# Sample pages laid out as four consecutive rows to a partition, a woven dilated pair, and later copies of new rows

## Chip, cores and metric

The kernel runs on one core of a Trainium2 chip. The metric is the device time of one execution in microseconds (us). One execution of each kernel is also recorded by the hardware profiler; its span (first to last instruction) is a little shorter than the time that is measured around it.

## What is computed

One layer of a hybrid decoder step. 1024 prompt rows and 8 samples with 8 new rows each go through one in-projection, two attention branches (a dilated window branch and a stick-breaking branch), a gated merge, an output projection and a gated convolutional FFN. The part that matters here is the attention of the samples: each reads a window buffer of three caches, and, for the stick-breaking branch, 4096 past positions, which lie in 32 pages of 128 positions that a page table names. Cut to what is touched:

```python
# dilated branch: three groups (window, dilation), combined by their softmax denominators
DILATED_GROUPS = ((128, 1), (512, 4), (2048, 16))
s = jnp.einsum('bqhd,bqjhd->bhqj', q, kg) * (HEAD_DIM ** -0.5)
lse = jax.nn.logsumexp(s, axis=-1)
p = jnp.exp(s - lse[..., None])
o = jnp.einsum('bhqj,bqjhd->bqhd', p, vg)
...
w = jax.nn.softmax(jnp.stack(lses, axis=0), axis=0)      # over the three groups
o = jnp.einsum('gbqh,gbqhd->bqhd', w, jnp.stack(outs, axis=0))

# stick-breaking branch: strictly causal, suffix sums over the positions
z = jnp.einsum('bqhd,blhd->bhql', q, k) * (HEAD_DIM ** -0.5) + sb_bias
log_1m = jnp.where(mask, jax.nn.log_sigmoid(-z), 0.0)
suffix = lax.cumsum(log_1m, axis=3, reverse=True) - log_1m
a = jnp.where(mask, jnp.exp(jax.nn.log_sigmoid(z) + suffix), 0.0)
o = jnp.einsum('bhql,blhd->bqhd', a, v)
```

A row of a page holds the keys and values of four heads of 64: 512 floats, 2 KB. A page of 128 rows is 256 KB in one piece of memory.

## The kernel before

The kernel is a row of stages with a barrier between them. Their places in the profiled span: `front_stage` (in-projection; names `fr_`) to about 518 us; `prompt_dilated_stage` (`pd_`) to about 661; `prompt_stick_stage` (`ps_`) to about 798; `sample_stage` (`sm_`, with `pg_` for buffers it shares with the stage before) to about 1105; `tail_stage` (`tl_`: gate merge, output projection, ConvFFN) to the end. In each stage the order on every engine is written out by hand; semaphores tie the engines together.

**Sample stage.** It runs 24 steps k. Steps with k % 3 < 2 are stick steps: each takes 16 pages, half of one sample's past (4.19 MB). Steps with k % 3 == 2 are window steps on the caches of one sample (3.41 MB). `load_pages` (L1054) loads for step k. SP's queue takes the page groups 0 and 1, POOL's takes 2 and 3, four pages a group. The load of step k waits for `v_done` of step k-4, since there are four half buffers (`SLOTS`). Before, the four pages of a group are a device loop (L1065): each pass reads the page number, then issues one DMA (L1067) that puts the page's 128 rows on 128 partitions, 2 KB on each. Steps 0 and 1 are loaded in the stage before, by the same function.

In a step, PE turns the keys: for each two pages four transposes (L1439) into `tbank`, which ACT (L1172) and DVE (L1174) move in turn, a 128x512 tile each, into `kt` in SBUF (`move`). Then come the scores (`sm_zbank`, L1452), the suffix sums with one position to an element (L1282), the weights `odds`, four transposes of the weights (`turn_weights`, L1506), and the values (L1516), which read the pages as they were loaded.

**Dilated stage.** It works on 48 units n: two head pairs hp of H = 24 units (three groups of eight query tiles). For hp 0, PE turns query and key rows (L750) and makes scores (L763). DVE adds the mask and takes the row maximum (L680). ACT takes the exponentials (L640). For hp 1 the scores follow in the same way, without turns. The log denominators (L644, L689) go to memory and back, since the three groups arrange positions in different ways: SP stores `pd_lse` to `ls` (L602) and loads `pd_every` (L607), first for hp 0 and, behind that on its queue, for hp 1. DVE and ACT make the shares of the groups from them (`shares` L695 to L710, `powers` L648), DVE scales the probabilities (L720), PE transposes them (L772), ACT moves them (L627) and PE multiplies by the values (L792, L797, L802). Before, every engine first does the scores of both head pairs and only then the probabilities of hp 0, then of hp 1. POOL, behind its row loads, issues `copy_new_rows`: 14 copies from `zs` to the outputs (L518 to L523), memory to memory.

Of the kernel before, what the change touches and what calls it, by code (L numbers as in the profile page):

```python
# [18 lines left out]
ds = bass.ds  # L19

P = 128
# [13 lines left out]
NPOOL = 320  # L35
# [475 lines left out]
def copy_new_rows(eng, o, zs, copied):  # L511

    n = 0
    for g, w in enumerate(WINDOWS):
        w = min(w, SEQ)
        for part, c0 in enumerate((KA + 256 * g, VA + 256 * g)):
            cols = slice(part * 256, part * 256 + 256)
            eng.dma_start(o[f"p{g + 1}"][:, cols], zs[SEQ - w:SEQ, c0:c0 + 256]).then_inc(copied, 16)  # L518
            eng.dma_start(o[f"s{g + 1}"][:, WINDOWS[g] - NS:WINDOWS[g], cols],
                          zs[SEQ:ROWS, c0:c0 + 256].rearrange("(b i) c -> b i c", i=NS)).then_inc(copied, 16)  # L520
            n += 2
    eng.dma_start(o["pb"], zs[0:SEQ, KB:ZC]).then_inc(copied, 16)
    eng.dma_start(o["sb"], zs[SEQ:ROWS, KB:ZC]).then_inc(copied, 16)  # L523
    eng.wait_ge(copied, 16 * (n + 2))
# [13 lines left out]
    return [((slice(64 * part, 64 * part + 64), slice(0, QT)), by_class[part])]  # L538


def prompt_dilated_stage(nc, K, a, o, zs, ls, oTd):


    with stage(nc, "pd") as s:
# [5 lines left out]
        H, N = len(UNITS), 2 * len(UNITS)  # L550
# [13 lines left out]
        lden_done, lse_done, chain, tops_done, powers_done, share_done = (s.sem(n) for n in (  # L564
            "lden_done", "lse_done", "chain", "tops_done", "powers_done", "share_done"))
        ls_stored, every_in = [s.sem(f"ls_stored{i}") for i in range(2)], [s.sem(f"every_in{i}") for i in range(2)]
        v_done, o_done, o_stored, copied = (s.sem(n) for n in ("v_done", "o_done", "o_stored", "copied"))
        LOADS = [(0, 0), (0, 1), (1, None), (2, None)]
        row_count = [16, 16, 64, 32]
        block = s.ctx.enter_context(nc.Block())  # L570
# [42 lines left out]
        @block.gpsimd  # L613
        def _(pool):
            load_rows(pool, krow, KA, k_in)
            load_values(pool, (2,), v_in[1])
            pool.wait_ge(v_in[1], 2 * 16)
            pool.wait_ge(v_in[0], 6 * 16)
            copy_new_rows(pool, o, zs, copied)

        @block.scalar
        def _(act):
            act.preload_act_table_set(EXP_LN)

            def move(e, dst, n):
                act.wait_ge(turned, e + 1)
                act.activation(dst, tbank[:, e % 2 * 512:e % 2 * 512 + n], ACT.Copy).then_inc(moved, 1)  # L627

            def move_rows(u):
                g, t = UNITS[u]  # L630
                move(u, qk[:, g, t, :, :].rearrange("p j c -> p (j c)"), 512)

            def exps(n):
                hp, u = n // H, n % H
                g, t = UNITS[u]
                wide = len(near[u]) * P
                act.wait_ge(nm_done, n + 1)
                for h in range(2):
                    x = pr[:, hp, at[u] + h * wide:at[u] + h * wide + wide]
                    act.activation(x, x, ACT.Exp, bias=nm[:, hp, g, t, h:h + 1], scale=SCALE,  # L640
                                   accum_out=den[:, hp, g, t, h:h + 1]).then_inc(exp_done, 1)
                if t == QT - 1:
                    act.wait_ge(exp_done, 2 * n + 2)
                    act.activation(lden[:, hp, g, :, :], den[:, hp, g, :, :], ACT.Ln).then_inc(lden_done, 1)  # L644

            def powers(hp):
                act.wait_ge(tops_done, hp + 1)
                act.activation(every[:, hp], every[:, hp], ACT.Exp).then_inc(powers_done, 1)  # L648

            def move_probs(n):  # L650
                if n >= 3:
                    act.wait_ge(v_done, n - 2)
                wide = at[n % H + 1] - at[n % H]
                move(H + n, pT[:, n % 3, 0:wide], wide)

            for u in range(H + 1):
                if u < H:
                    move_rows(u)
                if u >= 1:
                    exps(u - 1)  # L660
            for n in range(H, N):
                exps(n)
            for hp in range(2):
                powers(hp)
                for u in range(H):
                    move_probs(hp * H + u)

        @block.vector
        def _(dve):
# [44 lines left out]
            def scale(n):  # L714
                hp, u = n // H, n % H
                g, t = UNITS[u]
                wide = len(near[u]) * P
                for h in range(2):
                    x = pr[:, hp, at[u] + h * wide:at[u] + h * wide + wide]
                    dve.tensor_scalar(x, x, share[:, hp, g, t, h:h + 1], None, ALU.mult).then_inc(scaled, 1)  # L720
# [4 lines left out]
                    dve.tensor_copy(oT[:, hp, i * 512:i * 512 + 512], obank[:, i * 512:i * 512 + 512]).then_inc(o_done, 1)  # L725

            for n in range(N):
                scores(n)
                if n % QT == 2 and n >= QT:
                    log_sums(n // QT // 3 if n // QT % 3 else n // QT // 3 - 1, (n // QT - 1) % 3)  # L730
            log_sums(1, 2)
            for hp in range(2):
                shares(hp)
                for u in range(H):
                    scale(hp * H + u)
                    if hp == 1 and u == 3:
                        read_out(0)
            read_out(1)

        @block.tensor  # L740
        def _(pe):
# [64 lines left out]
            for u in range(H + 1):  # L806
                if u < H:
                    turn_rows(u)
                if u >= 1:
                    scores(u - 1)  # L810
            for n in range(H, N):
                scores(n)
            for n in range(N + 1):
                if n < N:
                    turn_probs(n)
                if n >= 1:
                    values(n - 1)


def prompt_stick_stage(nc, K, G, a, zs, oTd, extra_pool):  # L820
# [233 lines left out]

def load_pages(eng, G, a, groups, first, last, consumed=None):

    for k in range(first, last):
        u, half = k % SLOTS, k % 2 * (PAGES // 2)
        pages = G["pages"][u // 2]
        if k >= SLOTS:  # L1060
            eng.wait_ge(consumed, k - SLOTS + 1)
        for g in groups:
            if k % 3 < 2:
                at = k // 3 * PAGES + PAGES // 2 * (1 - k % 3) + 4 * g
                with eng.Fori(0, 4) as j:  # L1065
                    page = eng.value_load(G["table"][0:1, ds(j + at, 1)], min_val=0, max_val=NPOOL - 1)
                    eng.dma_start(pages[:, ds(j + (half + 4 * g), 1), :],  # L1067
                                  a["pool"][ds(page, 1), :, :].rearrange("a p c -> p a c")).then_inc(G["page_in"][u][g], 16)
            else:
                b = k // 3  # L1070
                src = (a["cache2"][b].rearrange("(k r) c -> k r c", r=4),
                       a["cache3"][b].rearrange("(k r) c -> k r c", r=16)[:, 0:4, :],
                       a["cache3"][b].rearrange("(k r) c -> k r c", r=16)[:, 4:8, :],
                       a["cache1"][b].unsqueeze(1))[g]
                eng.dma_start(pages[:, half + 4 * g:half + 4 * g + (4 if g < 3 else 1), :], src).then_inc(G["page_in"][u][g], 16)


def sample_stage(nc, K, G, a, zs, oTd):
# [3 lines left out]
    with stage(nc, "sm") as s:  # L1082
# [80 lines left out]
        def move(eng, k, e):  # L1163

            u = e % 2
            n = 512 if is_stick(k) or e < 6 else P
            eng.wait_ge(turned, k * 8 + e + 1)
            if k:
                eng.wait_ge(z_ready, k)
            dst, src = kt[:, u, e // 2, 0:n], tbank[:, u * 512:u * 512 + n]  # L1170
            if u == 0:
                eng.activation(dst, src, ACT.Copy).then_inc(moved[0], 1)  # L1172
            else:
                eng.tensor_copy(dst, src).then_inc(moved[1], 1)  # L1174
# [229 lines left out]
        def _(pe):  # L1404
# [96 lines left out]
            def turn_weights(k):  # L1501
                pe.wait_ge(a_done, k + 1)
                if k:
                    pe.wait_ge(a_moved, k)
                for j in range(4):
                    last = pe.transpose(abank[:, j * P:j * P + P], odds[:, k % 2, j * P:j * P + P], K["ident"][:, :])  # L1506
                last.then_inc(a_turned, 1)

            def values(k):
# [69 lines left out]
            turn_out_shared(NB - 1)  # L1579


def tail_stage(nc, K, a, o, gs, oTd):


    with stage(nc, "tl") as s:
# [41 lines left out]
        tp = ps[:, 2048:4096]  # L1627
        ups, dps = ps[:, 0:3072], ps[:, 3072:4096]

        small_in, gain_in, gain_f_in = s.sem("small_in"), s.sem("gain_in"), s.sem("gain_f_in")  # L1630
        wp_in, o_in, g_in = [s.sem(f"wp_in{i}") for i in range(2)], [s.sem(f"o_in{i}") for i in range(4)], [s.sem(f"g_in{i}") for i in range(2)]
        wp_hi_done, wp_lo_done, o_hi_done, o_lo_done, m_ready, gated, summed, m_hi_done, m_lo_done = (s.sem(n) for n in (
            "wp_hi_done", "wp_lo_done", "o_hi_done", "o_lo_done", "m_ready", "gated", "summed", "m_hi_done", "m_lo_done"))
# [19 lines left out]
        def _(sp):  # L1653
# [51 lines left out]
            for i in range(3):  # L1705
                n = 3 if i < 2 else 2
# [31 lines left out]
            for i in range(YS):  # L1738
                sp.wait_ge(y_stored[i], 16 * len(range(i, RT, YS)))
            sp.wait_ge(out_stored, 16)  # L1740

        @block.scalar
        def _(act):
# [546 lines left out]
def program(nc, a, o, scratch):  # L2290
    zs, gs, oTd = scratch["zs"], scratch["gs"], scratch["oTd"]
    with ExitStack() as ctx:
# [12 lines left out]
        with ExitStack() as c1:  # L2305
            s1 = Store(nc, c1, "h1")
            hT_hi, hT_lo = s1.sb("hi", [P, KD, ROWS], F32R), s1.sb("lo", [P, KD, ROWS], F32R)
            front_stage(nc, K, a, o, hT_hi, hT_lo, zs, gs, copied)
        prompt_dilated_stage(nc, K, a, o, zs, scratch["ls"], oTd)
        with ExitStack() as c1:  # L2310
            s1 = Store(nc, c1, "pg")
            G = {"pages": [s1.sb("pages", [P, PAGES, 512])], "table": s1.sb("table", [1, NB * PAGES], I32), "table_in": s1.sem("table_in"),
# [1 line left out]
                 "page_in": [[s1.sem(f"page_in{u}{g}") for g in range(4)] for u in range(SLOTS)]}  # L2314
            prompt_stick_stage(nc, K, G, a, zs, oTd, lambda pool: copy_caches(pool, a, o, copied, (0, 1)))
            sample_stage(nc, K, G, a, zs, oTd)
        tail_stage(nc, K, a, o, gs, oTd)
        with nc.Block() as block:
            @block.sync
            def _(sp):  # L2320
# [54 lines left out]
```

## Time and profile before

| quantity | value |
|---|---|
| median of 3 runs | 2104.75 us (2103.64 to 2106.57) |
| profiled execution, its own time | 2106.24 us |
| its span | 2104.4 us |
| mean granted TensorE clock | 0.956 |
| PE, DVE, ACT busy | 90%, 47%, 28% of the span |

The shares of busy time are averages over five stages that have different limits. A stage is read by its own windows: what each engine did there, what the DMA engines moved, and which wait ended last.

### The profile page before, as it was taken

What the parts mean: (1) busy time and instruction counts of PE and PEld (TensorE: products, weight loads), DVE (VectorE), ACT (ScalarE), POOL (GpSimd) and SP (SyncE); (2) the same over time, 40 slices, a digit from 0 to 9 for tenths busy, and PEclk for the clock granted to TensorE, in tenths of its full rate; (3) what the DMA queues carried; (4) which work ended last, traced back from release to release, by engine and by line L of the source; (5) the groups of instructions that cost most, each with busy time, mean ns of one, the idle gap of its engine ahead of it and who ended that gap; (6) DMA issues with size and microseconds to landing.
All of it is one profiled execution on the core that took longest, in us unless ns stands there. A gap on an engine that the chain in (4) does not pass through costs nothing. (4 is left out here: it accounts for less than half of the span.)

```text
span 2104.4 us, 31725 instructions
## 1 busy us (share of the span) xinstructions
PE 1900.3 (90%) x11702; PEld 1608.4 (76%) x11702; DVE 996.6 (47%) x1976; ACT 591.5 (28%) x982; POOL 116.8 (6%) x211
## 2 busy tenths in 40 slices
PE   6999999998767757888885999999999999999997
PEld 5777779998444444555555888999999999999995
DVE  4203441000453873555546635555455555545557
ACT  4211001111753762333322212311222132122113
POOL 0000000000200201222200000000000000000000
PEclk9999999999887976999997999999999999999998
DMA  5444448311833905999936701210121021112102
GB/s 205 167 162 167 162 168 325 121 54 60 221 65 120 332 1 181 335 334 347 334 147 215 240 24 31 61 40 24 56 60 40 20 60 47 42 30 60 40 5 109
DMA packets 134671, 274.22 MB, mean 130 GB/s; under 512 B 23641, under 2 KB 76010, under 8 KB 130666
## 3 DMA queue, kind: packets, MB, share of 16 engines
q1 hardware_dynamic: 113050, 153.93, 22.0%
q0 software_dynamic: 21520, 118.91, 16.0%
q8 instruction: 68, 1.11, 0.2%
q14 instruction: 33, 0.27, 0.0%
HBM read 243.37 MB, written 79.10 MB: 153 GB/s over the span
## 5 line engine op out<-in xcount | busy, mean ns | idle before, releaser
L2003 DVE TENSOR_TENSOR tl_x<-tl_x,tl_ps 128x512 f32<-128x512 f32 (+1 forms) x198 | 135.1, 686 | 195.5 <-PE tl_ps L2218 192.6
L485 PE MATMUL tl_ps<-tl_T_lo,tl_up_hi 128*128 128x364 f32 (+1 forms) x1008 | 222.3, 329 | 0.0
L485 PE MATMUL tl_ps<-tl_T_hi,tl_up_lo 128*128 128x364 f32 (+1 forms) x1008 | 222.3, 329 | 0.0
L485 PE MATMUL tl_ps<-tl_T_hi,tl_up_hi 128*128 128x364 f32 (+1 forms) x1008 | 222.2, 329 | 0.0
L485 PEld LDWEIGHTS tl_ps<-tl_T_hi,tl_up_hi 128*128 128x128 f32 x1008 | 174.9, 188 | 1.4
L485 PEld LDWEIGHTS tl_ps<-tl_T_hi,tl_up_lo 128*128 128x128 f32 x1008 | 174.8, 188 | 0.0
L485 PEld LDWEIGHTS tl_ps<-tl_T_lo,tl_up_hi 128*128 128x128 f32 x1008 | 174.7, 188 | 0.0
L456 PE MATMUL fr_ps<-fr_w_hi,h_hi 128*128 128x512 f32 x384 | 153.9, 401 | 0.0
L456 PE MATMUL fr_ps<-fr_w_lo,h_hi 128*128 128x512 f32 x384 | 152.5, 397 | 0.0
L456 PE MATMUL fr_ps<-fr_w_hi,h_lo 128*128 128x512 f32 x384 | 152.3, 397 | 0.0
L2218 PE MATMUL tl_ps<-tl_dn_lo,tl_f_hi 128*128 128x512 f32 x360 | 140.3, 390 | 0.0
L2218 PE MATMUL tl_ps<-tl_dn_hi,tl_f_hi 128*128 128x512 f32 x360 | 140.2, 390 | 0.0
L2218 PE MATMUL tl_ps<-tl_dn_hi,tl_f_lo 128*128 128x512 f32 x360 | 140.2, 389 | 0.0
L365 DVE TENSOR_TENSOR fr_w_lo<-fr_raw,fr_w_hi 128x4096 fp32r<-128x4096 f32 x9 | 39.8, 4425 | 172.2 <-ACT fr_w_hi L269 172.0
L1793 ACT ACTIVATE tl_c<-tl_ps,tl_cb,tl_cw 128x728 f32<-128x728 f32 x43 | 41.3, 960 | 248.5 <-PE tl_ps L485 240.9
L1806 ACT ACTIVATE tl_f_hi<-tl_c 128x1088 fp32r<-128x1088 f32 x21 | 23.4, 1115 | 294.3 <-DVE tl_c L1993 294.3
L1174 DVE COPY pg_kt<-sm_tbank 128x512 f32<-128x512 f32 x96 | 63.1, 658 | 64.5 <-PE sm_tbank L1439 64.0
L680 DVE CUSTOM_DVE_ANT_0 pd_pr<-pd_sbank,pd_mask 128x128 f32<-128x128 f32 (+1 forms) x96 | 29.9, 349 | 122.8 <-PE pd_sbank L763 122.2
L456 PEld LDWEIGHTS fr_ps<-fr_w_hi,h_hi 128*128 128x128 f32 x384 | 72.6, 189 | 18.9 <-issue 1.9
L485 PE MATMUL fr_ps<-h_hi,fr_w_lo 128*128 128x364 f32 (+1 forms) x384 | 86.2, 332 | 0.0
L456 PEld LDWEIGHTS fr_ps<-fr_w_hi,h_lo 128*128 128x128 f32 x384 | 72.6, 189 | 17.6
L456 PEld LDWEIGHTS fr_ps<-fr_w_lo,h_hi 128*128 128x128 f32 x384 | 72.7, 189 | 16.9
(294 smaller groups left out, 3421.2 us busy)
## 6 DMA issues: line engine op xcount, KB each, us to landing
out_s<-in_cache POOLq DMA_DIRECT2D x8, 4080.0 KB, 21.1
tl_raw<-in_w_up SPq DMA_DIRECT2D x44, 512.0 KB, 4.6
fr_raw<-in_w_in POOLq DMA_DIRECT2D x9, 2048.0 KB, 9.4
pg_pages<-in_pool SPq DMA_DIRECT2D x64, 256.0 KB, 4.4
pg_pages<-in_pool POOLq DMA_DIRECT2D x64, 256.0 KB, 4.6
sm_pages<-in_pool POOLq DMA_DIRECT2D x64, 256.0 KB, 4.9
sm_pages<-in_pool SPq DMA_DIRECT2D x64, 256.0 KB, 4.7
zs<-fr_zt SPq DMA_DIRECT2D x48, 256.0 KB, 2.0
```

The source lines that it names most:

```text
L365: dve.tensor_tensor(w_lo[:, p % 2, :, :], raw[:, p % 2, :, :], w_hi[:, p % 2, :, :].bitcast(F32), ALU.subtract).then_inc(lo_done, 1)
L456: last = pe.matmul(zbank[t % 3], h[:, k, t * P:t * P + P], w[:, p % 2, k, :], start=(m == 0), stop=(m == 3 * KD - 1))
L485: last = pe.matmul(out[:, n * 512:n * 512 + b - a], lhs, rhs[:, a:b], start=(i == 0), stop=(i == len(pairs) - 1))
L680: dve.tensor_tensor_reduce(out=pr[:, hp, at[u] + h * wide:at[u] + h * wide + wide], in0=sbank[:, bank:bank + wide], in1=mask[:, m0:m0 + wi ...
L1174: eng.tensor_copy(dst, src).then_inc(moved[1], 1)
L1793: act.activation(pieces(c[:, k, 0:FRONT]), front(u), ACT.Identity, bias=cb[:, ds(j + k * FT, 1)], scale=cw[:, 2, ds(j + k * FT, 1)]).then_ ...
L1806: act.activation(f_hi[:, u, :], c[:, 1, :], ACT.Copy).then_inc(f_hi_done, 1)
L2003: dve.tensor_tensor(x, x, banks[m % len(banks)][0:n, :], ALU.add).then_inc(added, 1)
L2218: last = pe.matmul(dps[0:n, k * 512:k * 512 + 512], x, w[:, k * 512:k * 512 + 512], start=(q == 0), stop=(q == 5))
```

## The change

Three parts.

1. **Pages.** The loop over the four pages of a group is written out. Page j of a group now lies on partitions 32j to 32j+31, four consecutive rows (8 KB) on each, in the place of the group's four slots. A tile of 128 partitions by 512 then holds one row of each partition from all four pages, so that positions come out four apart. `move` writes its tile into `kt` with a step of four elements in stick steps, and `turn_weights` reads `odds` with a step of four elements.
2. **Dilated pair.** With LAG = 12, the probabilities of hp 0 (first transposes, scaling, moves) run between the last 12 units of scores of hp 1, on PE, DVE and ACT.
3. **New rows.** `copy_new_rows` moves from POOL's queue in the dilated stage to POOL's queue in the tail, behind `u_ready` >= 1, with a semaphore of its own.

```diff
     for k in range(first, last):
...
         for g in groups:
             if k % 3 < 2:
                 at = k // 3 * PAGES + PAGES // 2 * (1 - k % 3) + 4 * g
-                with eng.Fori(0, 4) as j:
-                    page = eng.value_load(G["table"][0:1, ds(j + at, 1)], min_val=0, max_val=NPOOL - 1)
-                    eng.dma_start(pages[:, ds(j + (half + 4 * g), 1), :],
-                                  a["pool"][ds(page, 1), :, :].rearrange("a p c -> p a c")).then_inc(G["page_in"][u][g], 16)
+                for j in range(4):
+                    page = eng.value_load(G["table"][0:1, at + j:at + j + 1], min_val=0, max_val=NPOOL - 1)
+                    eng.dma_start(pages[32 * j:32 * j + 32, half + 4 * g:half + 4 * g + 4, :],
+                                  a["pool"][ds(page, 1), :, :].rearrange("a (x r) c -> (a x) r c", r=4)).then_inc(G["page_in"][u][g], 16)
...
             dst, src = kt[:, u, e // 2, 0:n], tbank[:, u * 512:u * 512 + n]
+            if is_stick(k):
+                dst, src = dst.rearrange("p (x r) -> p r x", r=4), src.rearrange("p (r x) -> p r x", r=4)
...
                 for j in range(4):
-                    last = pe.transpose(abank[:, j * P:j * P + P], odds[:, k % 2, j * P:j * P + P], K["ident"][:, :])
+                    x = odds[:, k % 2, :].rearrange("p (x r) -> p r x", r=4)[:, j, :] if is_stick(k) else odds[:, k % 2, j * P:j * P + P]
+                    last = pe.transpose(abank[:, j * P:j * P + P], x, K["ident"][:, :])
...
@@ prompt_dilated_stage
         def _(pool):
             load_rows(pool, krow, KA, k_in)
             load_values(pool, (2,), v_in[1])
-            pool.wait_ge(v_in[1], 2 * 16)
-            pool.wait_ge(v_in[0], 6 * 16)
-            copy_new_rows(pool, o, zs, copied)
...
+            for n in range(H, H + LAG):
+                exps(n)
+            powers(0)
+            for n in range(H + LAG, N):
+                exps(n)
+                move_probs(n - H - LAG)
+            for u in range(H - LAG, H):
+                move_probs(u)
+            powers(1)
+            for u in range(H):
+                move_probs(H + u)
...
             for n in range(N):
+                if n == H + LAG:
+                    shares(0)
                 scores(n)
+                if n >= H + LAG:
+                    scale(n - H - LAG)
...
-            for n in range(N + 1):
+            for n in range(H, N + 2 + H + LAG):
                 if n < N:
-                    turn_probs(n)
-                if n >= 1:
-                    values(n - 1)
+                    scores(n)
+                u = n - H - LAG - 1
+                if 0 <= u < N:
+                    turn_probs(u)
+                if u >= 1:
+                    values(u - 1)
...
@@ tail_stage
+        @block.gpsimd
+        def _(pool):
+            pool.wait_ge(u_ready, 1)
+            copy_new_rows(pool, o, zs, rows_copied)
```

On SP's queue, the first two pages of a group in `load_pages` before (the DMA puts a page on 128 partitions by 512 elements; the rows around it are the page number's load and the loop):

```order
L1065 UNCONDITIONAL_BRANCH
L1065 ISA
L1066 TENSOR_LOAD pg_table
L1066 ISA x2
L1067 ISA
L1067 DMA pg_pages<-in_pool 128x512
L1065 REGISTER_ALU
L1065 COMPARE_AND_BRANCH
```

and the same two places after:

```order
L1079 TENSOR_LOAD pg_table
L1079 ISA x2
L1080 ISA
L1080 DMA pg_pages<-in_pool 32x2048
L1079 TENSOR_LOAD pg_table
L1079 ISA x2
L1080 ISA
L1080 DMA pg_pages<-in_pool 32x2048
```

The branches are gone, and the same bytes go to 32 partitions instead of 128; POOL's queue changes in the same way.

On DVE in the dilated stage, before, the shares of hp 0 (L695 to L710) stand behind the last scores and log sums (L689), and the scaling (L720) follows in one run:

```order
L689 TENSOR_TENSOR pd_lse<-pd_lden,pd_nm 128x16
L695 TENSOR_TENSOR pd_top<-pd_every 128x48
...
L710 TENSOR_TENSOR pd_share<-pd_every,pd_least 128x16 x3
L720 TENSOR_SCALAR pd_pr<-pd_pr,pd_share 128x128 x2
L720 TENSOR_SCALAR pd_pr<-pd_pr,pd_share 128x256 x14
```

After, they stand ahead of the scores of unit 36 (L683 is the masked maximum, L723 the scaling):

```order
L688 TENSOR_SCALAR pd_nm<-pd_mx 128x2
L698 TENSOR_TENSOR pd_top<-pd_every 128x48
...
L713 TENSOR_TENSOR pd_share<-pd_every,pd_least 128x16 x3
L683 ISA pd_pr,pd_mx<-pd_sbank,pd_mask 128x128
L683 ISA pd_mx 128x1
L683 ISA pd_pr,pd_mx<-pd_sbank,pd_mask 128x128
L683 ISA pd_mx 128x1
L688 TENSOR_SCALAR pd_nm<-pd_mx 128x2
L723 TENSOR_SCALAR pd_pr<-pd_pr,pd_share 128x128 x2
L683 ISA pd_pr,pd_mx<-pd_sbank,pd_mask 128x256
```

So DVE now comes to the wait for `pd_every` of hp 0 twelve units of scores earlier. On PE the last scores (L763 before) were followed by the first transposes of probabilities (L772) in two separate runs:

```order
L763 MATMUL pd_sbank<-pd_qk 128x128 x16
L772 MATMUL pd_tbank<-all_ident,pd_pr 128x128 x6
L792 MATMUL pd_obank<-pd_pT,pd_vrow 64x128 x2
```

After, they alternate unit by unit (L771 scores, L780 transposes, L800 values):

```order
L771 MATMUL pd_sbank<-pd_qk 128x128 x2
L780 MATMUL pd_tbank<-all_ident,pd_pr 128x128 x4
L800 MATMUL pd_obank<-pd_pT,pd_vrow 64x128 x2
L771 MATMUL pd_sbank<-pd_qk 128x256 x2
L780 MATMUL pd_tbank<-all_ident,pd_pr 128x128 x4
L800 MATMUL pd_obank<-pd_pT,pd_vrow 64x128 x4
```

The number of matmuls stays the same; twelve units of scores moved in between transposes and values of hp 0.

## Rows read from the trace of the kernel before

**Rows 1.** Page, parts 1 and 2: span, and GB/s in 40 slices of 52.6 us.

```profile
span 2104.4 us, 31725 instructions
...
GB/s 205 167 162 167 162 168 325 121 54 60 221 65 120 332 1 181 335 334 347 334 147 215 240 24 31 61 40 24 56 60 40 20 60 47 42 30 60 40 5 109
```

**Rows 2.** Page, part 6: DMA issues, count, KB each, us to landing.

```profile
pg_pages<-in_pool SPq DMA_DIRECT2D x64, 256.0 KB, 4.4
```

**Rows 3.** Sample stage in windows of 6 us; last columns: PE clock, DMA share, GB/s.

```profile
core 0: us, PE busy (x) PEld busy (x) DVE busy (x) ACT busy (x) POOL busy (x), PEclk, DMA share, GB/s
833.00:839.00 6.00, 5.68 (x40) 3.95 (x43) 2.78 (x6) 1.40 (x3) 0.00 (x0) 0.77 0.01 3
...
851.00:857.00 6.00, 5.08 (x47) 3.75 (x40) 2.10 (x4) 2.97 (x6) 2.13 (x4) 1.00 1.03 357
857.00:863.00 6.00, 5.68 (x61) 2.42 (x60) 3.67 (x8) 1.50 (x4) 0.00 (x0) 1.00 0.99 401
...
1067.00:1073.00 6.00, 5.31 (x56) 3.27 (x49) 3.97 (x7) 3.02 (x6) 0.00 (x0) 1.00 0.90 378
1073.00:1079.00 6.00, 5.51 (x66) 3.38 (x64) 2.96 (x6) 1.90 (x4) 0.00 (x0) 1.00 0.02 8
```

**Rows 4.** Timeline, POOL: first page load behind `v_done` (start us, us, engine, line).

```profile
842.73 0.54 POOL L1067 DMA_DIRECT2D pg_pages<-in_pool  x1 [21.80 <-issue]
```

**Rows 5.** Timeline, PE in the sample stage: transposes of steps 22 and 23.

```profile
1069.44 1.09 PE L1439 MATMUL sm_tbank<-all_ident,sm_pages 128*128 128x128 f32 x8
1070.88 1.10 PE L1439 MATMUL sm_tbank<-all_ident,sm_pages 128*128 128x128 f32 x8 [0.34 <-ACT pg_kt L1172]
...
1080.96 1.07 PE L1439 MATMUL sm_tbank<-all_ident,sm_pages 128*128 128x128 f32 x8
```

**Rows 6.** Groups of instructions, sample stage: count, then busy us, mean ns.

```profile
L1172 ACT ACTIVATE pg_kt<-sm_tbank 128x512 f32<-128x512 f32 x88 | 52.5, 596 | 77.6 <-PE sm_tbank L1439 77.6
...
L1174 DVE COPY pg_kt<-sm_tbank 128x512 f32<-128x512 f32 x88 | 60.8, 691 | 61.1 <-PE sm_tbank L1439 60.6
L1282 DVE TENSOR_TENSOR_SCAN sm_suffix<-sm_soft,all_ones 128x512 f32<-128x512 f32 x16 | 19.6, 1225 | 21.7 <-ACT sm_soft L1199 21.7
```

**Rows 7.** Dilated stage in windows of 5 us, columns as in rows 3.

```profile
530.00:535.00 5.00, 5.00 (x22) 3.20 (x20) 1.50 (x10) 2.56 (x7) 0.00 (x0) 0.50 1.05 344
...
545.00:550.00 5.00, 3.41 (x24) 2.16 (x24) 2.65 (x19) 4.40 (x17) 0.00 (x0) 1.00 1.08 214
550.00:555.00 5.00, 3.33 (x23) 2.12 (x24) 1.88 (x11) 4.43 (x17) 0.00 (x0) 1.00 1.04 218
555.00:560.00 5.00, 2.36 (x16) 1.22 (x15) 1.41 (x11) 3.13 (x11) 0.00 (x0) 0.93 1.06 248
```

**Rows 8.** Timeline, 541 to 544 us: loads onto 64 partitions each, from two queues.

```profile
541.49 1.25 SPq L583 DMA_DIRECT2D pd_qrow<-zs  x2
...
541.77 1.41 POOL L583 DMA_DIRECT2D pd_krow<-zs  x2 [14.97 <-PE pd_tbank L750]
```

**Rows 9.** Tile `pd_pT`: duration ns min/median/max; L797 writes with a step of four elements.

```profile
L792 PE MATMUL pd_obank<-pd_pT,pd_vrow x120: 272/273/476, 603.3 to 642.7; 128*64 128x128 f32 x120
...
L797 PE MATMUL pd_obank<-pd_pT,pd_vrow x96: 272/273/324, 613.9 to 650.6; 128*64 128x128 f32 x96
```

**Rows 10.** Timeline, dilated stage: gaps on PE between scores and probabilities.

```profile
591.95 4.28 SPq L607 DMA_DIRECT2D pd_every<-ls  x8
...
598.38 0.21 DVE L695 TENSOR_TENSOR pd_top<-pd_every 128x48 f32<-128x48 f32 x1 [2.98 <-DMA pd_every<-ls]
...
601.70 1.64 PE L772 MATMUL pd_tbank<-all_ident,pd_pr 128*128 128x128 f32 x6 [10.11 <-DVE pd_pr L720]
...
629.09 0.44 PE L772 MATMUL pd_tbank<-all_ident,pd_pr 128*128 128x128 f32 x2 [2.47 <-DVE pd_pr L720]
```

**Rows 11.** Waits of SP's queue, 560 to 600 us: total, times, longest.

```profile
SPq L607 <- DMA ls<-pd_lse: 15.6, 1, 15.6
```

**Rows 12.** Waits of SP's queue in the tail.

```profile
SPq L58 <- DVE tl_up_lo L1954: 638.2, 21, 46.2
```

More of the change, by code:

```diff
@@ L538, in class_tiles, with prompt_dilated_stage @@
     return [((slice(64 * part, 64 * part + 64), slice(0, QT)), by_class[part])]
-def prompt_dilated_stage(nc, K, a, o, zs, ls, oTd):
+def prompt_dilated_stage(nc, K, a, zs, ls, oTd):
     with stage(nc, "pd") as s:
@@ L566, in prompt_dilated_stage @@
         ls_stored, every_in = [s.sem(f"ls_stored{i}") for i in range(2)], [s.sem(f"every_in{i}") for i in range(2)]
-        v_done, o_done, o_stored, copied = (s.sem(n) for n in ("v_done", "o_done", "o_stored", "copied"))
+        v_done, o_done, o_stored = (s.sem(n) for n in ("v_done", "o_done", "o_stored"))
+        LAG = H // 2
         LOADS = [(0, 0), (0, 1), (1, None), (2, None)]
@@ L660, in _ @@
                     exps(u - 1)
-            for n in range(H, N):
+            for n in range(H, H + LAG):
                 exps(n)
[L663 to L666, printed above, removed]
+            powers(0)
[7 more added lines that the diff above has]
+                move_probs(H + u)
         @block.vector
@@ L731, in _ @@
             log_sums(1, 2)
[L732 to L737, printed above, removed]
+            for u in range(H - LAG, H):
+                scale(u)
+            shares(1)
+            for u in range(H):
+                scale(H + u)
+                if u == 3:
+                    read_out(0)
             read_out(1)
@@ L810, in _ @@
                     scores(u - 1)
-            for n in range(H, N):
-                scores(n)
-            for n in range(N + 1):
+            for n in range(H, N + 2 + H + LAG):
                 if n < N:
-                    turn_probs(n)
-                if n >= 1:
-                    values(n - 1)
+                    scores(n)
[4 more added lines that the diff above has]
+                    values(u - 1)
 def prompt_stick_stage(nc, K, G, a, zs, oTd, extra_pool):
@@ L1579, in _, with tail_stage @@
             turn_out_shared(NB - 1)
-def tail_stage(nc, K, a, o, gs, oTd):
+def tail_stage(nc, K, a, o, zs, gs, oTd):
     with stage(nc, "tl") as s:
@@ L1628, in tail_stage @@
         ups, dps = ps[:, 0:3072], ps[:, 3072:4096]
-        small_in, gain_in, gain_f_in = s.sem("small_in"), s.sem("gain_in"), s.sem("gain_f_in")
+        small_in, gain_in, gain_f_in, rows_copied = s.sem("small_in"), s.sem("gain_in"), s.sem("gain_f_in"), s.sem("rows_copied")
         wp_in, o_in, g_in = [s.sem(f"wp_in{i}") for i in range(2)], [s.sem(f"o_in{i}") for i in range(4)], [s.sem(f"g_in{i}") for i in range(2)]
@@ L2308, in program @@
             front_stage(nc, K, a, o, hT_hi, hT_lo, zs, gs, copied)
-        prompt_dilated_stage(nc, K, a, o, zs, scratch["ls"], oTd)
+        prompt_dilated_stage(nc, K, a, zs, scratch["ls"], oTd)
         with ExitStack() as c1:
@@ L2316, in program @@
             sample_stage(nc, K, G, a, zs, oTd)
-        tail_stage(nc, K, a, o, gs, oTd)
+        tail_stage(nc, K, a, o, zs, gs, oTd)
         with nc.Block() as block:
```

## The prediction

> **What bounds the kernel now.** I read the page's slices first, to see which stages move memory [rows 1]. The slices between 842 and 1000 us stand at 334 to 347 GB/s, above the rest but for two: the sample stage leans on its loads, the stages around it do not. So I cut that stage into windows [rows 3], and asked there whether the loads or the engines set the step.
>
> The engines do, but barely. PE is busy 4.9 to 5.7 us of 6. Its idle gaps between the pairs of transposes are 0.34 us and end with ACT's move [rows 5]: the pair period is 1070.88 - 1069.44 = 1.44 us, of which 1.09 is PE's own work. Steps 22 and 23 start 1080.96 - 1069.44 = 11.5 us apart [rows 5]. The loads from step 4 on begin at 843 us [rows 4] and end about 1072, since the DMA share falls from 0.90 to 0.02 at 1073 [rows 3]. Counted from the kernel's sizes, they carry 13 stick steps x 4.19 MB = 54.5 MB and 7 window steps x 3.41 MB = 23.9 MB: 78.4 MB in 229 us, 342 GB/s. The share is 1.03 at 357 GB/s where pages load, and 0.99 at 401 where caches load, which put 8 KB to each of 128 partitions [rows 3]. The DMA engines have nothing to spare, then: step 23 starts its transposes at 1080.96, 8.5 us after the last load landed, and that is the whole slack. Whatever makes a page load slower by more than some ten per cent moves the end of the stage. What makes it faster gains nothing.
>
> In the dilated stage the view of rows 10 shows two gaps on PE between scores and probabilities: 10.1 us before the first transposes of hp 0, 2.5 us before those of hp 1. The first ends a chain through memory: the stores of the log denominators took 15.6 us to be seen [rows 11], while the 14 copies ran, so `pd_every` was issued at 591.95 and DVE's shares began at 598.38 [rows 10].
>
> **The change part by part.**
>
> *Page loads, onto 32 partitions.* The bytes and the number of loads stay (64 on each of four lines, 256 KB [rows 2]); the unrolled loop saves branches on SP and POOL, which wait for nothing but slots and cost nothing now: 0. What changes is that one load writes a quarter of the partitions. No row before has that. The nearest are loads onto 64 partitions: in the dilated stage SP and POOL issue the halves of query and key rows at 541.5 and 541.8 [rows 8], and while these and their fellows land the share is full, 1.04 to 1.08, at 214, 218 and 248 GB/s, against 344 at the same share where 128 partitions are loaded [rows 7]. Both halves and both queues were in flight, and the rate stayed low. In the new loads both queues also go through the partitions in the same order, quarter by quarter, starting at the same semaphore. I take the mean of the three, 227 GB/s, as the rate of page loads; caches stay at 401 to 410.
>
> The stage then follows its loads: they end at 843 + 54.5 MB / 0.227 (240 us) + 23.9 MB / 0.41 (58 us) = 1141 us in place of 1072. Of the 69 us the slack takes 8.5: **+60 us**. By the same sum 214 GB/s gives +75, 248 gives +40, half of what 128 partitions reach (178) gives +126, and from 303 GB/s on it is 0. Faster than the pages now load gives no gain, for the engines set the step.
>
> The Trainium skill speaks against this change at this place: "SBUF — State Buffer", section "Door 1: The DMA port swizzle (why `[64,N]` ≈ `[32,N]`)", says that the bandwidth of a load depends on how many of 16 ports its partitions reach, that partitions 0 to 31 reach eight, and that two loads onto the two halves do not add up; its table has 189 GB/s for 32 partitions and 328 for 128. By 189 GB/s the sum would be 54.5 / 0.189 = 288 us in place of 240, some +108 us in all, called an estimate from that page. The rows on 64 partitions agree in kind and are a little better in size [rows 7].
>
> *Moves with a step of four elements.* 64 of ACT's 88 and 64 of DVE's 88 moves (16 stick steps x 4) now write every fourth element. They take 596 and 691 ns [rows 6]. No row shows such a write into SBUF. From below: matmuls that write PSUM with a step of four elements take 273 ns, as those that write in one piece do [rows 9]: 0. From above: DVE's slowest instruction on a tile of this size, the scan, takes 1225 ns [rows 6], 0.53 us more than the move. At that a pair's period grows by 0.45 to 0.55 us, 16 x 4 x 0.5 = 32 us in all. Under the slow loads it is hidden: three steps take 34.5 us now, 38.5 with it, and their loads 2 x 4.19 / 0.227 + 3.41 / 0.41 = 45. So **0** in the forecast, and 0 to +32 where the loads are not slow.
>
> The Trainium skill's "Advanced Engine Details and Errata", section "Memory Cachelines", has lines of 16 bytes in SBUF and a penalty where each access opens a new line, which a step of four floats does; it would bring the upper end. Its companion rule, that a step in PSUM slows matmuls, is not borne out here: 273 against 273 ns [rows 9].
>
> *`turn_weights` with a step of four.* 64 transposes of some 0.28 us; doubled, +18 us on PE, 0 by the same rows 9; hidden in the same way.
>
> *Woven pair, and copies out of the stage.* With the copies gone the stores need not wait 15.6 us [rows 11], so `pd_every` of hp 0 can be there some 11 us earlier, about 587 us. DVE now waits for it ahead of the scores of unit 36, and behind that wait stand the last 12 maxima, for which ACT's exponentials and PE's scores wait in turn: part of the 10.1 us gap comes back as a stall of all three, some 3 us. Then scores and probabilities fill each other's waits until the end of hp 0. hp 1 waits again for its own trip through memory; its gap of 2.5 us [rows 10] grows as hp 0 ends earlier. I reckon the first transposes of hp 1 at 624 instead of 629 us: **-5 us**, between 0 (the stall eats the gain) and -12 (both gaps go).
>
> *Copies in the tail.* 14 issues on POOL, which does nothing else there, some 8.5 MB where the slices show 24 to 60 GB/s for the most part [rows 1], and where weight loads wait 638 us for buffers that DVE frees [rows 12]: **0**, at most +3.
>
> *Sum.* 2106.2 (the profiled execution, span 2104.4) + 60 + 0 - 5 + 0 = 2161. The median lies 1.5 us below that execution: **2160 us**.
>
> **Rivals.**
>
> *Only the strided moves cost.* The quarters load fast enough (303 GB/s or more), since SP's and POOL's loads drift apart onto different partitions, but ACT and DVE move slowly. 2104.75 + 30 - 5 = 2130. For it: a step between writes that no row has. Against it: rows 9, and rows 7 for its condition.
>
> *The other side: the loads keep up, and the woven pair wins.* The two queues issue 256 KB each some 1.5 us; if SP's load fills one half of the partitions while POOL's fills the other, the two halves together give what 128 partitions give, above the 303 GB/s that decide. If moves also stay at their 596 and 691 ns, the sample stage is as before, and the gain of the dilated stage is left: 2104.75 - 5 = 2100. For it: pieces of 8 KB move at 401 GB/s, better than the 357 of 2 KB [rows 3]. Against it: both halves were in flight in rows 7 too.
>
> *Nothing moves.* As above, but the weave does not do what it says: DVE's early wait for `pd_every` stops the scores for as long as the gap was, and the stage ends where it did: 2104 to 2106.
>
> *Half the rate throughout.* Both queues are always on the same quarter, and page loads get half of the 357 GB/s of 128 partitions [rows 3]: 178 GB/s, 2104.75 + 126 - 5 = 2226. It is the far end of the slow loads; the rows at 214 to 248 [rows 7] speak against so low a rate. The section of the Trainium skill named above has this rule.
>
> **How the numbers follow.** Slow loads 0.57 (of these 0.06 at the far end), only moves 0.13, other side 0.22, nothing 0.08. A measurement of this kernel tells about 0.2%, 4 us, from no change. Faster 0.22, same 0.08, slower 0.70. The likeliest case alone has 2140 (248 GB/s) to 2188 (200 GB/s: +92 - 5 and something for idle clocks). Since the other side has 0.22, the range reaches down to it: 2097 to 2188, which leaves out the far end and what is beyond 0.2 in all.
>
> **What would show it.** Page loads: in windows of the sample stage a full share at 214 to 250 GB/s, landing times of page loads well above 4.4 us, PE gaps in the steps that end with a page load, the last load landing near 1140. If the rate stays over 303, the step has failed. Moves: the mean of L1172's and L1174's successors on 128x512 in stick steps, 596 and 691 or near 1000 and 1225. Weave: PE's gap of 10.1 us gone, a stall on DVE ahead of the shares of hp 0, first transposes of hp 1 near 624. Copies: waits of SP in the tail unchanged. The prediction is wrong if the two queues' loads complement each other.

## The result, and the profile after

The changed kernel takes 2197.27 us (median of 4 runs, 2188.67 to 2205.80) against 2105.03 before: ratio 1.0438, 95% interval 1.0396 to 1.0479, or 92 us slower. The sign was forecast, and so was its place. The size was not: 2160 was forecast, and 2197 lies above the range (2097 to 2188). The profiled execution took 2196.63 us (span 2194.8), so the traces are 90.4 us apart.

Four rows cut that difference by stage. From the trace before: the last store of the dilated stage, the last transposes of the prompt stick stage (the columns of a tile's view end with the first and the last start in us), the last stage-ending store of the sample stage, and the span.

```profile
L610 SPq DMA_DIRECT2D oTd<-pd_oT x2: 338/338/338, 631.8 to 658.2; - x2
...
L1022 PEld LDWEIGHTS ps_tbank<-all_ident,ps_odds x144: 137/142/231, 678.2 to 796.0; 128*128 128x128 f32 x144
...
L1154 SPq DMA_DIRECT2D oTd<-sm_oT x1: 388/388/388, 1105.5 to 1105.5; - x1
```

The same from the trace after:

```profile
L611 SPq DMA_DIRECT2D oTd<-pd_oT x2: 338/338/338, 628.6 to 654.1; - x2
...
L1031 PEld LDWEIGHTS ps_tbank<-all_ident,ps_odds x144: 138/143/231, 674.1 to 793.3; 128*128 128x128 f32 x144
...
L1167 SPq DMA_DIRECT2D oTd<-sm_oT x1: 383/383/383, 1196.5 to 1196.5; - x1
```

and from its page the span, GB/s in 40 slices of 54.9 us, and the landing times of page loads (part 6):

```profile
span 2194.8 us, 30891 instructions
...
GB/s 201 161 160 160 160 188 354 52 41 140 69 22 230 184 107 224 253 255 238 237 240 97 220 180 39 149 30 57 57 37 21 57 57 38 19 57 57 39 1 108
...
pg_pages<-in_pool SPq DMA_DIRECT2D x64, 256.0 KB, 20.9
pg_pages<-in_pool POOLq DMA_DIRECT2D x64, 256.0 KB, 14.6
```

| stretch | before | after | difference |
|---|---|---|---|
| to the last store of the dilated stage | 658.2 | 654.1 | -4.1 |
| from there to the last transposes of the prompt stick stage | 137.8 | 139.2 | +1.4 |
| from there to the last store of the sample stage | 309.5 | 403.2 | **+93.7** |
| tail | 998.9 | 998.3 | -0.6 |

The third line is called the sample stretch below. The 334 to 347 GB/s of that stage [rows 1] have become 224 to 255, and a page load that landed after 4.4 us [rows 2] now takes 14.6 to 20.9. In windows of 10 us after (columns as in rows 3):

```profile
850.00:860.00 10.00, 7.56 (x116) 5.84 (x109) 4.40 (x7) 4.18 (x6) 2.57 (x5) 1.00 1.02 213
890.00:900.00 10.00, 6.28 (x59) 4.84 (x52) 2.91 (x5) 2.97 (x4) 1.09 (x2) 0.78 1.01 227
910.00:920.00 10.00, 4.71 (x22) 3.66 (x21) 3.97 (x6) 3.66 (x4) 3.96 (x8) 0.63 1.01 317
1030.00:1040.00 10.00, 4.41 (x72) 3.19 (x62) 1.91 (x4) 1.88 (x3) 1.09 (x2) 0.94 1.03 224
1160.00:1170.00 10.00, 9.14 (x50) 6.36 (x54) 4.28 (x7) 3.44 (x4) 0.00 (x0) 0.57 0.24 99
```

The DMA share is full while only 213 to 227 GB/s move where pages alone are loaded, 317 where loads of caches are among them, against 357 and 401 [rows 3]. PE now waits for pages, which it never did before. The waits of PE in the stage (total us, times, longest):

```profile
PE sm_tbank L1454 <- DMA sm_pages<-in_pool: 31.6, 7, 8.4
PE sm_tbank L1454 <- DMA pg_pages<-in_pool: 24.2, 5, 7.3
PE sm_tbank L1454 <- ACT pg_kt L1187: 23.0, 46, 1.5
```

These 56 us are not the whole 94: in windows with long waits the granted clock is lower (0.63 and 0.57 of 2.4 GHz from 910 and from 1160 us, so 1.2 GHz for most of them; 1.00 in the same work before [rows 3]), and PE's own work takes longer there.

### The profile page after: what moved, and what is told of

It is laid out like the page before. It is cut to its first block and busy times, and to the rows that moved or that the text cites. A ratio compares the mean times of both kernels' runs of the same rounds, so it can differ in the third digit from the quotient of the medians.

```text
span 2194.8 us, 30891 instructions
## 1 busy us (share of the span) xinstructions
PE 1936.9 (88%) x11702; PEld 1639.3 (75%) x11702; DVE 1019.0 (46%) x1976; ACT 622.5 (28%) x982; POOL 111.5 (5%) x210
## 5 line engine op out<-in xcount | busy, mean ns | idle before, releaser
L1189 DVE COPY pg_kt<-sm_tbank 128x512 f32<-128x512 f32 x96 | 87.3, 909 | 133.7 <-PE sm_tbank L1454 133.4
L1187 ACT ACTIVATE pg_kt<-sm_tbank 128x512 f32<-128x512 f32 x96 | 85.7, 892 | 144.4 <-PE sm_tbank L1454 144.4
L1454 PE MATMUL sm_tbank<-all_ident,sm_pages 128*128 128x128 f32 x360 | 66.5, 339 | 47.7 <-DMA sm_pages<-in_pool 31.6
L1454 PE MATMUL sm_tbank<-all_ident,pg_pages 128*128 128x128 f32 x360 | 68.9, 345 | 42.6 <-DMA pg_pages<-in_pool 24.2
L1454 PEld LDWEIGHTS sm_tbank<-all_ident,sm_pages 128*128 128x128 f32 x360 | 51.4, 174 | 62.4 <-DMA sm_pages<-in_pool 33.5
L1454 PEld LDWEIGHTS sm_tbank<-all_ident,pg_pages 128*128 128x128 f32 x360 | 52.3, 177 | 58.7 <-DMA pg_pages<-in_pool 25.4
## 6 DMA issues: line engine op xcount, KB each, us to landing
pg_pages<-in_pool SPq DMA_DIRECT2D x64, 256.0 KB, 20.9
pg_pages<-in_pool POOLq DMA_DIRECT2D x64, 256.0 KB, 14.6
```

Of the source, the lines that this page charges most:

```text
L1454: last = pe.transpose(tbank[:, hp * 512 + j * P:hp * 512 + j * P + P], page(k, 4 * g + j)[:, hp * P:hp * P + P], K["ident"][:, :])
```

## Experiments

Each kernel starts from the kernel before, unless the text says otherwise. The sample stretch is worked out as in the table above, from the two rows of each kernel's profile. It is that of one execution, while the median is that of 4 to 12; the kernel before was run again beside the others, with medians of 2104.4 to 2106.0.

| kernel | median us | ratio, 95% interval | sample stretch us |
|---|---|---|---|
| before | 2104.4 to 2106.0 | | 309.5 |
| all of the change | 2197.27 | 1.0438 (1.0396 to 1.0479) | 403.2 |
| weave and copies | 2102.44 | 0.9979 (0.9969 to 0.9989) | 307.3 |
| copies alone | 2102.76 | 0.9990 (0.9982 to 0.9999) | 309.5 |
| weave alone | 2115.26 | 1.0045 (1.0032 to 1.0058) | 307.3 |
| page layout alone | 2196.71 | 1.0415 (1.0395 to 1.0435) | 398.9 |
| loads alone | 2194.93 | 1.0436 (1.0382 to 1.0489) | 399.0 |
| step of four alone | 2131.27 | 1.0131 (1.0111 to 1.0150) | 333.0 |
| loads, queues on opposite halves | 2188.14 | 1.0396 (1.0374 to 1.0417) | 398.4 |
| loads, every fourth partition | 2105.13 | 1.0007 (0.9996 to 1.0017) | 309.0 |
| loads, every second of a half | 2185.79 | 1.0385 (1.0366 to 1.0403) | 384.2 |
| loads, 64 neighbours | 2167.44 | 1.0290 (1.0271 to 1.0309) | 362.1 |
| loads alone, caches cut | 2150.47 | 1.0240 (1.0196 to 1.0284) | 347.1 |
| step of four in PE's transposes | 2105.23 | 0.9998 (0.9988 to 1.0009) | 309.7 |

### Which part lost the time

**Page layout alone**, and **weave and copies** alone: the two complements.

```diff
 page layout alone (move and turn_weights go with it):
-                    eng.dma_start(pages[:, ds(j + (half + 4 * g), 1), :], ...
+                    eng.dma_start(pages[32 * j:32 * j + 32, half + 4 * g:half + 4 * g + 4, :], ...
+                dst, src = dst.rearrange("p (x r) -> p r x", r=4), src.rearrange("p (r x) -> p r x", r=4)
+                    x = odds[:, k % 2, :].rearrange("p (x r) -> p r x", r=4)[:, j, :] if is_stick(k) else ...
 weave and copies (loops on ACT and DVE in the same manner):
-            copy_new_rows(pool, o, zs, copied)
+            copy_new_rows(pool, o, zs, rows_copied)
-            for n in range(N + 1):
+            for n in range(H, N + 2 + H + LAG):
```

> Part 1 alone (loads onto 32 partitions, moves and turns with a step of four). The whole change lost 92 us and the dilated stage gained about 4: 2105 + 96 = 2201 us. Rival: the later copies in the tail cost something of the 92: below 2195.

> Parts 2 and 3 alone (woven pair, copies in the tail); pages load and move as before. If the whole loss sits in the page layout and the dilated stage gained what its last store shows (654.1 against 658.2 us), 2105 - 4 = 2101 us. Rival: the gain of the dilated stage is given back in the next stages (first transposes of the prompt stick stage came 4 us earlier, its last ones only 2.7), so 2103 to 2105.

The layout alone is 2196.71, the whole change 2197.27: the loss is in the layout. Whether the later copies cost a few us of it, these medians cannot tell (their runs spread over 13 and 17 us); the tail, 998.3 us against 998.9, says that they do not. Weave and copies without the layout have the lowest ratio here, 0.9979, a gain of 4.4 us (2 to 7 by the interval) that the change as a whole buries.

### The dilated stage: weave or copies

```diff
 copies alone:
-            pool.wait_ge(v_in[0], 6 * 16)
-            copy_new_rows(pool, o, zs, copied)          # dilated stage
+            copy_new_rows(pool, o, zs, rows_copied)     # tail stage
 weave alone: the loops on PE, ACT and DVE as after, copies where they were
```

> Part 3 alone. If the copies' traffic is what held the stores of the log denominators for 15.6 us, the gap of 10.1 us on PE shrinks to some 4 us by itself and most of the gain is here: 2100 to 2102 us. Rival: the weave is needed for the gain, then 2105 as before.

> Part 2 alone, the copies stay in the dilated stage. If the copies hold the stores, DVE waits for pd_every of the first head pair until about 598 us with twelve units of maxima behind it: 2105 to 2112 us, no gain or a loss. Rival: the weave covers the wait: 2100 us.

The copies alone gave 0.9990, at the edge of what can be told; PE's gap ahead of the first transposes of probabilities is 7.3 us with them, not the 4 that were expected. The weave alone lost 0.45%, more than either theory had. The rows of the weave alone say why. SP's wait for the stores:

```profile
SPq L608 <- DMA ls<-pd_lse: 11.6, 1, 11.6
```

DVE's wait for `pd_every`, and PE's gap ahead of the first transposes of probabilities, in its timeline:

```profile
598.72 0.21 DVE L701 TENSOR_TENSOR pd_top<-pd_every 128x48 f32<-128x48 f32 x1 [10.09 <-DMA pd_every<-ls]
...
602.66 0.69 PE L783 MATMUL pd_tbank<-all_ident,pd_pr 128*128 128x128 f32 x2 [13.38 <-DVE pd_pr L726]
```

and the same two in the timeline of weave and copies together, where SP's longest wait for the stores is 3.1 us:

```profile
587.88 0.21 DVE L698 TENSOR_TENSOR pd_top<-pd_every 128x48 f32<-128x48 f32 x1 [3.04 <-DMA pd_every<-ls]
...
591.81 0.69 PE L780 MATMUL pd_tbank<-all_ident,pd_pr 128*128 128x128 f32 x2 [6.33 <-DVE pd_pr L723]
```

With the copies in the stage the stores come late whatever the order, `pd_every` is there at 598.7 as before (598.38 [rows 10]), and the weave has only moved DVE's wait ahead of twelve units of scores, which now wait behind it: the last store moves from 658.2 to 664.3. Without the copies the same wait is 3.0 us long. The weave needs the copies gone; the copies gone need no weave for most of what they give (last store at 654.3 with the copies alone, 653.6 with both).

### The layout: loads or moves

```diff
 loads alone (load_pages as after; move and turn_weights as before):
-                    eng.dma_start(pages[:, ds(j + (half + 4 * g), 1), :], ...
+                    eng.dma_start(pages[32 * j:32 * j + 32, half + 4 * g:half + 4 * g + 4, :], ...
 step of four alone (load_pages as before):
+            if is_stick(k):
+                dst, src = dst.rearrange("p (x r) -> p r x", r=4), src.rearrange("p (r x) -> p r x", r=4)
```

> Only the loads of part 1: a page on 32 partitions, 8 KB each; moves and turns write in one piece as before, so positions inside four pages come in another order than the scores need. If the loads alone set the sample stage, the moves of 1.07 and 1.05 us were hidden: within 10 us of the page layout as a whole, 2185 to 2200 us. Rival: slow moves share in the loss, then 2165 to 2175 us.

> Only the step of four elements in move and turn_weights; the loads are as before, so positions come in another order than the scores need. If moves of 1.07 and 1.05 us instead of 0.60 and 0.69 stand on the path of PE when loads keep up, 64 pairs x 0.4 us: 2105 + 26 = 2131 us. Rival: they are hidden beside PE: 2105 us.

The loads alone make the sample stretch 399.0 us; the step alone makes it 333.0 where nothing else is slow, 23.5 longer than before. Both together, the page layout alone, stand at 398.9: not 89.5 + 23.5 longer, but 89.4. The slow moves lie wholly beside the slow loads. (The profiled execution of the whole change has 403.2 with the same code in this stage; 4 us is what two executions differ by.) The moves in the trace of the step alone (columns: duration ns min/median/max):

```profile
L1174 ACT ACTIVATE pg_kt<-sm_tbank x77: 277/1070/1119, 859.1 to 1097.3; 128x512 f32<-128x512 f32 x71, 128x128 f32<-128x128 f32 x6
L1176 DVE COPY pg_kt<-sm_tbank x77: 291/1066/1089, 859.5 to 1097.8; 128x512 f32<-128x512 f32 x71, 128x128 f32<-128x128 f32 x6
```

Against 596 and 691 ns [rows 6], that is 0.47 and 0.38 us more. Where the step stands decides that price:

```diff
-                        last = pe.transpose(tbank[:, hp * 512 + j * P:hp * 512 + j * P + P],
+                        out = tbank[:, hp * 512:hp * 512 + 512].rearrange("p (x r) -> p r x", r=4)[:, j, :] if is_stick(k) else \
+                            tbank[:, hp * 512 + j * P:hp * 512 + j * P + P]
+                        last = pe.transpose(out,
```

> The kernel before, with the step of four elements in PE's transposes (they write PSUM with a step of four) in place of the moves, which write SBUF in one piece; loads as before, so positions come in another order than the scores need. If a step costs PE nothing in PSUM: moves 0.60 and 0.69 us, 2105 us. If it costs there what it costs in the moves: about 2131 us, as with the step in move and turn_weights.

With PE's transposes writing PSUM by the step and the moves writing SBUF in one piece, nothing changes (0.9998). The transposes take what they took, 273 ns, and the moves as well:

```profile
L1441 PE MATMUL sm_tbank<-all_ident,pg_pages x296: 272/273/330, 860.9 to 1061.4; 128*128 128x128 f32 x148
L1172 ACT ACTIVATE pg_kt<-sm_tbank x80: 277/597/599, 861.6 to 1084.0; 128x512 f32<-128x512 f32 x73, 128x128 f32<-128x128 f32 x7
L1174 DVE COPY pg_kt<-sm_tbank x80: 291/692/693, 862.0 to 1085.0; 128x512 f32<-128x512 f32 x73, 128x128 f32<-128x128 f32 x7
```

### The loads: how many partitions, or which

All four change the loads alone; moves and turns write in one piece.

```diff
 opposite halves:        for j in ((0, 1, 2, 3) if g < 2 else (2, 3, 0, 1)):
 every fourth:           pages[j:P:4, half + 4 * g:half + 4 * g + 4, :]
 every second of a half: pages[64 * (j % 2) + j // 2:64 * (j % 2) + 64:2, half + 4 * g:half + 4 * g + 4, :]
 64 neighbours:          pages[64 * (j % 2):64 * (j % 2) + 64, half + 4 * g + j // 2 * 2:half + 4 * g + j // 2 * 2 + 2, :]
```

> As the loads-only kernel, but POOL takes the pages of a group in the order 2, 3, 0, 1, so that SP loads onto partitions 0 to 63 while POOL loads onto 64 to 127; moves and turns in one piece. If the two halves add up when both are in flight, page loads come back to 300 GB/s or more and the time to 2105 to 2120 us. If loads onto different halves do not add up (the rule of the Trainium skill's page SBUF, section Door 1), no change against the loads-only kernel: 2185 to 2200 us.

> As the loads-only kernel, but page j of a group goes to partitions j, j+4, j+8 and so on: again 32 partitions with 8 KB each, now spread over all 128; moves and turns in one piece. If it matters which partitions are written, the page loads run at 340 GB/s or more: 2105 us. If it is their number (32) or the size of the pieces, no change: 2185 to 2200 us.

> As the kernel that spreads a page over every fourth partition, but over every second partition of one half: 32 partitions out of 0 to 63, or out of 64 to 127, 8 KB each; positions in another order as there. If spreading as such heals the rate: 2105 us. If both halves must be reached by one load: as the loads-only kernel, 2185 to 2200 us.

> As the loads-only kernel, but a page goes to 64 partitions in one piece of the array (0 to 63, the next 64 to 127), two rows of 2 KB on each; moves and turns in one piece as before, so positions come in another order than the scores need. If the half of the partitions is what limits a load, 64 neighbours are no better than 32: 2180 to 2200 us. If the number of partitions limits it, about half of the loss: 2130 to 2150 us.

The queues on opposite halves change nothing that can be told (sample stretch 398.4 against 399.0). Nor do they at the start of step 4, which the two queues begin 0.4 us apart: from 842 to 862 us, windows of 2 us show 217 to 258 GB/s. Every fourth partition gives it all back: 32 partitions, 8 KB each, 2105.13 us, sample stretch 309.0. (Its profiled execution took 2111.08; the excess lies in the stage before, 144.7 us there against 137.8.) Three windows of that kernel:

```profile
850.00:860.00 10.00, 8.83 (x128) 6.58 (x129) 4.37 (x10) 2.95 (x8) 3.87 (x8) 1.00 0.97 338
880.00:890.00 10.00, 8.17 (x125) 6.02 (x123) 5.71 (x15) 3.32 (x8) 3.47 (x8) 1.00 1.01 413
...
900.00:910.00 10.00, 8.82 (x84) 5.28 (x80) 5.89 (x11) 4.02 (x8) 3.26 (x7) 1.00 0.58 191
```

against two of the queues on opposite halves:

```profile
850.00:860.00 10.00, 8.79 (x85) 5.06 (x83) 4.99 (x10) 3.63 (x7) 1.04 (x2) 1.00 1.01 239
890.00:900.00 10.00, 7.67 (x47) 5.07 (x47) 4.17 (x12) 1.79 (x3) 0.00 (x0) 0.74 1.01 236
```

So neither the number 32 nor pieces of 8 KB make a load slow: which partitions one load covers does. Pages in 8 KB pieces over all partitions even load at up to 413 GB/s, where 2 KB pieces had 357 [rows 3], and leave the DMA engines idle time (share 0.58), which gains nothing, since the engines set the step. Spread over one half only, most of the loss is back (384.2); both halves must be reached by the same load. The 64 neighbours fall between the two expectations (362.1): their loads also alternate between the halves, as in the kernel with every second of a half, which leaves 22 us that come from twice the partitions, from pieces of half the size, or from both. That is not told apart.

### The size: what the window steps cost beside slow pages

```diff
+                cut = 4 if k < SLOTS else 1
-                eng.dma_start(pages[:, half + 4 * g:half + 4 * g + (4 if g < 3 else 1), :], src)...
+                eng.dma_start(pages[:, half + 4 * g:half + 4 * g + (cut if g < 3 else 1), :], src[:, 0:cut if g < 3 else 1, :])...
```

> The loads-only kernel (2194.9 us); from step 4 on each load of caches 2 and 3 brings one row of four, which leaves out 16.5 MB of the 23.9 MB that the window steps load from there on (the other rows keep what was there). If caches pass at 410 GB/s beside the slow page loads, as the prediction had it, 16.5 / 0.41 = 40 us less: 2155. If they pass at the mean rate of what is in flight, about 320 GB/s, 52 us less: 2143. If they are held to the rate of the pages, 225 GB/s, 73 us less: 2122.

The sample stretch falls from 399.0 to 347.1: 51.9 us for 16.5 MB, 318 GB/s. But the trace is of the quickest of this kernel's four runs (2141.57 us). The medians fall by 44.5, the ratios by 41 us give or take 15, so by them 40 and 52 stay open and only 73 is out. Nor does the window at 317 GB/s decide it: it holds pages and caches, and half the time at 227 with half at 410 would give the same mean. What the caches take in the DMA engines stands in the view of the DMA queues, in a stretch in which SP's queue brings caches (packets, MB, share of the 16 engines' time). After the change, from 1004.8 to 1017.4 us:

```profile
q1 hardware_dynamic: 293, 2.06, 61.9%
```

and with every fourth partition, from 859.6 to 868.6:

```profile
q1 hardware_dynamic: 324, 2.28, 60.1%
```

That is 2.06 MB in 7.8 us of the engines' time, 264 GB/s, against 2.28 MB in 5.4 us, 421 GB/s. The seven such stretches after the change show 264 to 365. So caches do pass more slowly beside slow pages; how much that costs in all, some 52 us for the 16.5 MB or nearer to 40, is an estimate.

## Why the prediction missed its size

- **What bounds the kernel: right.** The engines set the step with 8.5 us to spare; the loads that reach all partitions leave the stage as it was (309.0, 309.5), though they move up to 413 GB/s, and the loads that do not reach them make the stage follow.
- **The rate of page loads, 227 GB/s: right.** Windows in which pages alone load show 213 to 227 (and up to 235 in others). In part that is luck. It is the mean of three windows said to hold loads onto 64 partitions [rows 7]; the third, at 248, also holds value loads onto 128 partitions, which SP's queue issues from 542.8 us on and which take some 18 us to land. The first two alone, 216 GB/s, would have given +73 by the same sum.
- **"Caches stay at 401 to 410": this term failed.** Beside slow page loads they pass at 264 to 365 GB/s. At the 318 of the two traces, 23.9 MB take 75 us, not 58, which is 17 of the missing 34 us of the stage (93.7 against 60). That share is an estimate, since the medians leave room for less.
- **"Of the 69 us the slack takes 8.5": this term failed too.** It assumed that after the last load the stage needs what it needed before, 24.6 us (1105.5 - 1072.4 - 8.5). The rows after, of the transposes of steps 22 and 23:

```profile
1159.91 1.97 PE L1454 MATMUL sm_tbank<-all_ident,sm_pages 128*128 128x128 f32 x8 [3.87 <-DMA sm_pages<-in_pool]
1162.29 1.94 PE L1454 MATMUL sm_tbank<-all_ident,sm_pages 128*128 128x128 f32 x8 [0.41 <-ACT pg_kt L1187]
...
1173.44 1.07 PE L1454 MATMUL sm_tbank<-all_ident,sm_pages 128*128 128x128 f32 x8
```

  The loads ended about 1163 us (the share of the window from 1160 is 0.24), but step 22 had waited for its pages until 1159.9 and step 23 could only begin at 1173.4. SP's loads land later than POOL's (20.9 against 14.6 us), so a step's last pages can land beside the next step's caches. And PE worked at a granted clock of 0.57 there, the pair period being 2.38 us instead of 1.44 [rows 5]. From the last load to the last store it took 33.5 us: 9 more than assumed. Loads that began 51 us behind the last transposes of the stage before, not 47 (844.4 - 793.3 against 842.7 - 796.0), make 4 more; what is left of the 34, some 4, would be the rate of the pages (224 GB/s by the same sum).
- **Moves hidden in the forecast, up to +32 alone: right.** Nothing beside the loads (398.9 against 399.0); 23.5 us alone. The rival that only moves cost did not happen because its condition, quick loads, did not.
- **The Trainium skill's rule, "SBUF — State Buffer", section "Door 1: The DMA port swizzle (why `[64,N]` ≈ `[32,N]`)".** Its sense is borne out: 32 neighbours are slow, and by its table of ports every fourth partition reaches all of them (338 to 413 GB/s). That loads onto the two halves do not add up stands in the same page's section "Can I just issue two DMAs to hit both halves?"; the runs agree (398.4 against 399.0). The 189 GB/s for 32 partitions, an estimate of +108 us, came nearer to the 94 us of the stage than the forecast's 60, but by luck, since pages move at 213 to 227 here. That 64 neighbours do as 32 is not what the runs show (362.1 against 384.2, the 64 in pieces of half the size).
- **Weave and copies, -5: right within a microsecond, but not by the path it gave.** The dilated stage ends 4.1 us earlier, and the two parts alone gain 4.4 (0.9979). The copies alone bring the stage's end to 654.3, so that the weave adds 0.7 us to them; by itself it costs 6.1 (664.3). DVE's stall was 2.5 us where some 3 were reckoned, hp 1's first transposes at 625.9 where 624 was. But PE's gap was not gone: it is 5.8 us, at another place. SP's wait for the stores was 3.0 us. The timeline after:

```profile
588.54 0.21 DVE L698 TENSOR_TENSOR pd_top<-pd_every 128x48 f32<-128x48 f32 x1 [2.51 <-DMA pd_every<-ls]
...
592.47 0.69 PE L780 MATMUL pd_tbank<-all_ident,pd_pr 128*128 128x128 f32 x2 [5.79 <-DVE pd_pr L723]
...
625.90 0.69 PE L780 MATMUL pd_tbank<-all_ident,pd_pr 128*128 128x128 f32 x2 [3.02 <-DVE pd_pr L723]
```

- **Copies in the tail, 0: right.** 998.3 against 998.9 us. By the kernel's sizes they carry 6.0 MB, not the 8.5 that the forecast took, which changes nothing here.
- **The range.** Its upper end took the rate of pages down to 200 GB/s and left the caches and the end of the stage at their old values. Both belong to the same shortage, and move with it.

## What to carry to other kernels

Before a layout puts one transfer on a part of the partitions, look for rows in which such a transfer has a full DMA share, and read the GB/s there. Here longer pieces did not make up for it, and a second queue on the other half did not either, while the same number of partitions spread over all of them cost nothing. When a stage turns from its engines to its loads, do not give the quick loads their old rate (caches passed at 264 to 365 GB/s beside slow pages, at 401 to 410 before), and take the steps that are left at the end at the clock and order that waiting gives them. A step of four elements was best put where PE writes PSUM: there it was free, in the moves into SBUF it cost 0.4 to 0.5 us for each 128x512 tile.

## What had not been expected of the hardware

- 32 partitions with 8 KB each, every fourth of 128, are loaded as fast as 128 partitions with 2 KB (sample stretch 309.0 and 309.5 us).
- A write into SBUF with a step of four floats takes ACT 1070 and DVE 1066 ns for 128x512, from 596 and 691: the two engines, which differ without the step, are the same with it.
- Memory-to-memory copies delay small stores on another queue: SP waited 15.6 us [rows 11] for 8 stores of the log denominators under the copies, 3.0 without them.
